# Rounded fp32 products on TensorE: the moving operand read, and the result written, in 64-byte pieces from two halves by turns, last piece first

## The chip, the cores and the metric

The kernel runs on one core of a Trainium2 chip. The metric is the device time in microseconds of one execution; less is better. Nothing else runs on the chip's other cores.

## What is computed

Two small language-model blocks are run one after the other on one sequence of 256 tokens with 1024 features, everything in float32 by the reference. Cut to its products:

```python
# first model, one layer
proj = rmsnorm(x) @ w_in[l]                  # 1024 x 5632: gates, values, convolution
o    = hgrn2_chunkwise(q, k, log_f, v)       # recurrence in chunks of 64 tokens, 8 heads
x    = x + (g_a * (y_a @ w_branch_hg[l]) + g_b * (y_b @ w_branch_conv[l])) @ w_out[l]
x    = x + peer_ffn(rmsnorm(x), ...)         # 128 x 128 single-neuron experts, top 16 of 8 heads
# second model, two layers
x = x + swiglu(rmsnorm(x), w_gate, w_up, w_down)    # 1024 -> 2816 -> 1024, four of these
x = x + even_mixer(...)                      # stick-breaking attention and pooling
x = x + odd_mixer(...)                       # block attention, 16 heads
out = rmsnorm(x)
```

The PEER layer is done densely: all 16384 experts are streamed as 128 slabs of `u` and 128 of `v`, and a table of gates `G` picks those that count.

## The kernel before, in words

Activations lie feature by token: 128 features on the partitions, eight such tiles (`KT = 8`), 256 tokens along the free dimension (`T = 256`). Weights come from HBM as slabs of 128 x 1024 fp32 (512 KB), one DMA each, into a ring of four (`RING = 4`).

A weight or an activation in fp32 is split in two rounded parts, `hi` (the value rounded to the type float32r) and `lo` (the rest, rounded too). ScalarE casts `w_hi` from `raw` (L715) and VectorE subtracts to get `w_lo` (L1219). A product then is three rounded products that accumulate in one PSUM bank: hi·hi, hi·lo and lo·hi. These are the "rounded products". Unrounded fp32 products remain in the first four slabs, in the early part of the expert scores (`early_scores`, L2370s), in the gates (`weights`, L2444) and in attention.

Every product is issued through the helper `mm` (L2029, the call at L2030), so almost all rows of the profile bear L2030, and the tile names tell them apart. In such a row `acc<-w_hi,mid_hi` means: result to `acc`, then the moving operand, then the stationary one or the reverse, as the program's names are sorted; the shape at the end is that of the moving operand. Each product carries its own load of the stationary 128 x 128 block (PEld rows).

The rounded products are issued at these places:

- `three` (L2035): the three products for one 128 x 128 block of a weight, 256 moving columns. Used by `project` (L2067), by the branch stage and by the down projection of the feed-forward blocks (`acc` rows).
- `wide` (L2057): for one slab, eight products with 512 moving columns (256 of `h_hi` and 256 of `h_lo`, 8 KB apart in a partition, in one pass against `w_hi`) and then eight with 256 columns against `w_lo`. Results go to a bank of `front`.
- `first_two` (L2086): the first two slabs of a stage, by turns as the activations come.
- `project_tokens` (L2104): here the weight moves, as two runs of 128 columns from neighbouring ring slots, 4 KB apart.
- the seeded `drain` (L2198 to L2206): the value side of the PEER layer, 12 products per slab with 512 moving columns of a weight, into the four banks of `acc`.

In `mlp` (L2152) the work goes in steps. A step of the PEER layer is one `wide` and one seeded `drain`; a step of a feed-forward block is two `wide` (gate and up) and one `drain` of 24 products through `three`. The front of step s is issued before the drain of step s - 1, so the activation function of a step is done by ScalarE and VectorE while TensorE works on the next front. The order is written out by hand on every engine; semaphores (`lo_ready`, `mid_lo_ready`, `scaled_ready`, `slab_used`) join them.

In the buffers `w_hi`, `w_lo`, `h_parts`, `mid_hi` and `mid_lo` every block that a product reads begins at a multiple of 512 bytes from the start of `raw`. `y_hi` and `y_lo`, the operands of three output projections, lie in the arena and begin 288 bytes past such a multiple.

Of the kernel before, what the change touches and what calls it, by code (L numbers as in the profile page):

```python
# [28 lines left out]
P = 128  # L29
T = 256  # L30
D = 1024
KT = D // P
# [15 lines left out]
RING = 4  # L48
# [76 lines left out]

GATES_AT = 10
LOOP_STEPS = NKEYS - EARLY

N_MIXC = P * (2 + len(LEVELS)) + T
N_ATTC = P * 2 + 3 * P + 3 * P + 4 * T  # L130
# [62 lines left out]
def build(nc, stream, x_in, cols_in, ones_in, keys_in, wpool_in, mixc_in, attc_in, out):  # L193
# [49 lines left out]
    def pair_buf(c, tt):  # L243

        return tile[:, 2 * (c // 2 % 2) + tt, :]
# [5 lines left out]
    with ExitStack() as ctx:  # L251
# [7 lines left out]
        w_hi = sb("w_hi", W_HI, [RING, D], F32R)  # L259
        w_lo = sb("w_lo", W_LO, [RING, D], F32R)  # L260
        h_parts = sb("h_parts", H_HI, [2, KT, T], F32R)
        assert H_LO == H_HI + KT * T
        h_hi, h_lo = h_parts[:, 0, :, :], h_parts[:, 1, :, :]
# [115 lines left out]
        banks = acc[:, :, :].rearrange("p (b a) t -> p b (a t)", b=4)  # L379
# [1648 lines left out]
        def _(pe):  # L2028
            def mm(out, lhsT, rhs, start, stop, **kw):  # L2029
                return nc.tensor.matmul(out, lhsT, rhs, start=start, stop=stop, **kw)  # L2030

            def wait_slab(n, turn=None, per=0):
                pe.wait_ge(lo_ready, n + 1 if turn is None else turn * per + (n + 1))

            def three(out, s, c, r_hi, r_lo, start, stop, **kw):  # L2035

                hi, lo = w_hi[:, s, c:c + P], w_lo[:, s, c:c + P]
                mm(out, hi, r_hi, start, False, **kw)
                mm(out, hi, r_lo, False, False, **kw)
                return mm(out, lo, r_hi, False, stop, **kw)  # L2040
# [16 lines left out]
            def wide(bank, slot):  # L2057

                for k in range(KT):
                    mm(bank, w_hi[:, slot, k * P:(k + 1) * P], h_parts[:, :, k, :], k == 0, False,  # L2060
                       skip_group_check=True)
                for k in range(KT):
                    ins = mm(bank[:, 0:T], w_lo[:, slot, k * P:(k + 1) * P], h_hi[:, k, :], False, k == KT - 1,
                             skip_group_check=True)
                return ins

            def project(name, i, n, hi, lo, lows=None, ks=range(KT), parts={}, sum_of=None):  # L2067
# [18 lines left out]
            def first_two(outs, n, q_, together):  # L2086

                wait_slab(n + 1)
                for k in range(KT):
                    pe.wait_ge(nh_hi, 8 * q_ + k + 1)  # L2090
                    for f, out in enumerate(outs):
                        s, c = (n + f) % RING, k * P
                        mm(out, w_hi[:, s, c:c + P], h_hi[:, k, :], k == 0 and not (f and together), False,
                           skip_group_check=True)
                        mm(out, w_lo[:, s, c:c + P], h_hi[:, k, :], False, False, skip_group_check=True)
                for f, out in enumerate(outs):
                    for k in range(KT):
                        if f == 0:
                            pe.wait_ge(nh_lo, 8 * q_ + k + 1)
                        ins = mm(out, w_hi[:, (n + f) % RING, k * P:(k + 1) * P], h_lo[:, k, :], False,  # L2100
                                 k == KT - 1, skip_group_check=True)
                    ins.then_inc(slab_used, 1)

            def project_tokens(name, i, c, n, hi, lo):  # L2104

                j = tile_at[name] + i
                if c == 0:

                    free_tile(j)
                    free_tile(j + 1)  # L2110
                elif c >= 4:
                    pe.wait_ge(tile_read["act"], reads("act", j - 3))
                wait_slab(n + 1)
                s = n % RING
                assert s % 2 == 0
                for tt in range(TT):
                    o = pair_buf(c, tt)
                    for k in range(KT):
                        a, b = hi[:, k, tt * P:(tt + 1) * P], lo[:, k, tt * P:(tt + 1) * P]
                        w = [part[:, s:s + 2, k * P:(k + 1) * P] for part in (w_hi, w_lo)]  # L2120
                        mm(o, a, w[0], k == 0, False)
                        mm(o, b, w[0], False, False)
                        ins = mm(o, a, w[1], False, k == KT - 1)
                ins.then_inc(slab_used, 2)
# [27 lines left out]
            def mlp(n0, steps, fronts_, done, seeded, banks_done, q=None, more=0, late_sum=False):  # L2152
# [39 lines left out]
                def drain(s, n, turn=None, turns=0, last=False, used=1):  # L2192

                    S0 = done + s
                    wait(turn, turns, mid_lo_ready, S0 + 1)
                    wait_slab(n, turn, turns * per_step)
                    begin = s == 0 and not seeded and turn is None
                    for b in range(4 if seeded else 0):  # L2198

                        a, c = [part[:, s % 2, b // 2 * P:(b // 2 + 1) * P] for part in (mid_hi, mid_lo)]  # L2200
                        hi, lo = [part[:, n % RING, b % 2 * D // 2:(b % 2 + 1) * D // 2] for part in (w_hi, w_lo)]
                        mm(banks[:, b, :], a, hi, False, False, skip_group_check=True)
                        mm(banks[:, b, :], c, hi, False, False, skip_group_check=True)
                        ins = mm(banks[:, b, :], a, lo, False, False, skip_group_check=True)
                        if last:
                            ins.then_inc(bank_done, 1)  # L2206
                    for m in range(0 if seeded else KT):

                        ins = three(acc[:, m, :], n % RING, m * P, mid_hi[:, s % 2, :], mid_lo[:, s % 2, :],
                                    begin and m % 2 == 0, False, skip_group_check=True)  # L2210
                        if last and m % 2:

                            ins.then_inc(bank_done, 1)
                    if not last:
                        ins.then_inc(slab_used, used)
                    else:
                        pe.wait_ge(bank_done, banks_done + 4)
                        pe.sem_inc(slab_used, 1)

                feed(0, n0)  # L2220
                n = n0 + fronts_
# [7 lines left out]
                if q == 2:  # L2229

                    for tt in range(TT):
                        pe.wait_ge(token_diag_ready, tt + 1)
                        ins = mm(tile[:, 2, tt * P:(tt + 1) * P], ones, final_diag[:, tt, :], True, True)
# [71 lines left out]
            n = first["w_in"]  # L2305
            for i in range(44):
                if i in (MIX_V, MIX_V + 2):
                    project_tokens("w_in", i, i - MIX_V, n + i, h_hi, h_lo)
                elif i < PLAIN:
                    free_tile(i)  # L2310
                    pe.wait_ge(landed[i], 16)
                    for k in range(KT):
                        if i == 0:
                            pe.wait_ge(h0_by["dve" if k & 2 else "act"], k // 4 * 2 + k % 2 + 1)
                        ins = mm(tile_buf(i), raw[:, i, k * P:(k + 1) * P], h0[:, k, :], k == 0, k == KT - 1)
# [9 lines left out]
                if i == FIRST_LEVEL + 18:  # L2325
# [3 lines left out]
                    for pair in range(HEADS // 2):  # L2329
                        ins = outputs(vv, pair, fr[:, pair, :],  # L2330
                                      lambda h: (S[:, h % 2, h // 2, :], S_off[:, h % 2, h // 2, :],
                                                 S[:, 2 + h % 2, h // 2, :]))
# [10 lines left out]
            n = first["branch"]  # L2343
# [10 lines left out]
            n = first["w_out"]  # L2354
            for m in range(8):
                project("w_out", m, n + m, h_hi, h_lo)
            if "peer" in first:
# [29 lines left out]
                n = first["wquery"]  # L2387
# [334 lines left out]
```

## Time and profile before

| | |
|---|---|
| median of 3 runs | 2041.25 us |
| lowest, highest | 2041.19, 2041.49 us |
| span of the profiled execution, first to last instruction | 2039.6 us |
| PE (products) busy | 2005.6 us, 98% |
| PEld (weight loads) busy | 1822.9 us, 89% |
| DVE, ACT, POOL busy | 1508.3, 1123.1, 59.9 us |
| mean granted clock of TensorE | 0.998 |
| DMA share of 16 engines, queue 1 | 52.5% |

For the profiled execution the profile gives the span; the timed runs are 1.6 to 1.9 us above it, which is what lies around it.

How to read it: PE is busy nearly all the time, but the duration of a product in a row includes a pipelined end that overlaps the next product. So the cost of one product is not its duration but the distance from its start to the start of the next one, and that is read from the timeline or from a run of products in the chain of work (its time divided by its count). Unrounded fp32 products show as two records each. The granted clock is 1.00 in every stretch used below, that is 2.4 GHz.

### The profile page before, as it was taken

What the parts mean: (1) busy time and instruction counts of PE and PEld (TensorE: products, weight loads), DVE (VectorE), ACT (ScalarE), POOL (GpSimd) and SP (SyncE); (2) the same over time, 40 slices, a digit from 0 to 9 for tenths busy, and PEclk for the clock granted to TensorE, in tenths of its full rate; (3) what the DMA queues carried; (4) which work ended last, traced back from release to release, by engine and by line L of the source; (5) the groups of instructions that cost most, each with busy time, mean ns of one, the idle gap of its engine ahead of it and who ended that gap; (6) DMA issues with size and microseconds to landing.
All of it is one profiled execution on the core that took longest, in us unless ns stands there. A gap on an engine that the chain in (4) does not pass through costs nothing.

```text
span 2039.6 us, 37233 instructions
## 1 busy us (share of the span) xinstructions
PE 2005.6 (98%) x13232; PEld 1822.9 (89%) x13232; DVE 1508.3 (74%) x2564; ACT 1123.1 (55%) x1835; POOL 59.9 (3%) x40
## 2 busy tenths in 40 slices
PE   7999999999999999999999999999999999999998
PEld 6999999988888888888888999999999999999998
DVE  5868898877777777777777667776667667957666
ACT  5445537965555555555555555755555555655554
POOL 0000430000000000000000000000000000000000
PEclk9999999999999999999999999999999999999999
DMA  6445543055565666655665555455555555445553
GB/s 214 135 135 190 205 142 104 24 174 187 189 192 192 187 189 192 191 189 187 206 231 173 187 186 174 135 169 188 187 186 178 185 185 186 156 143 177 185 188 111
DMA packets 101466, 353.73 MB, mean 173 GB/s; under 512 B 11392, under 2 KB 16640, under 8 KB 101120
## 3 DMA queue, kind: packets, MB, share of 16 engines
q1 hardware_dynamic: 100944, 350.13, 52.5%
q10 hardware_dynamic: 432, 2.36, 0.3%
q8 instruction: 62, 1.02, 0.2%
q14 instruction: 28, 0.23, 0.0%
HBM read 348.77 MB, written 3.67 MB: 173 GB/s over the span
## 4 chain that ended last, share of the span: by engine, by line
PE 90%; DVE 7%; ACT 2%; issue 1%; DMA 0%; SPq 0%; DVEq 0%; ACTq 0%
PE front L2030 38%; PE acc L2030 35%; PE tile L2030 16%; DVE w_lo L1219 2%; ACT w_hi L715 1%; DVE rstd L1241 1%; ACT h_parts L741 0%; DMA raw<-stream 0%; PE front L2587 0%; DVE cand L1688 0%; DVE h_parts L1248 0%; DVE sq L1230 0%; DVE conv L1573 0%; DVE rest L1657 0%; DVE top_i L1653 0%
## 5 line engine op out<-in xcount | busy, mean ns | idle before, releaser
L1219 DVE TENSOR_TENSOR w_lo<-raw,w_hi 128x1024 fp32r<-128x1024 f32 x612 | 747.0, 1223 | 85.4 <-ACT w_hi L715 84.9
L715 ACT CAST w_hi<-raw 128x1024 fp32r<-128x1024 f32 x628 | 654.3, 1044 | 137.6 <-PE tile L2030 60.8
L2030 PE MATMUL front<-h_parts,w_hi 128*128 128x512 f32 (+1 forms) x2432 | 586.4, 377 | 4.2 <-ACT h_parts L741 2.5
L2030 PEld LDWEIGHTS front<-h_parts,w_hi 128*128 128x128 f32 x2432 | 436.5, 189 | 80.2 <-issue 2.4
L2030 PE MATMUL front<-h_parts,w_lo 128*128 128x256 f32 x2272 | 337.2, 282 | 0.0
L2030 PEld LDWEIGHTS front<-h_parts,w_lo 128*128 128x128 f32 x2272 | 318.8, 190 | 20.6
L2030 PE MATMUL tile<-h_parts,w_hi 128*128 128x256 f32 x1344 | 247.8, 286 | 5.1 <-DVE w_lo L1219 2.6
L2030 PEld LDWEIGHTS tile<-h_parts,w_hi 128*128 128x128 f32 x1344 | 209.5, 192 | 8.2 <-issue 4.9
L1304 DVE TENSOR_TENSOR scaled<-front,scaled 128x512 f32<-128x512 f32 x76 | 52.6, 692 | 215.1 <-ACT scaled L779 215.1
L2030 PE MATMUL acc<-w_hi,mid_hi 128*128 128x512 f32 x512 | 200.9, 392 | 2.1 <-DVE mid_lo L1793 1.7
L783 ACT ACTIVATE scaled<-scaled 128x256 f32<-128x256 f32 x188 | 78.6, 418 | 223.4 <-DVE scaled L1307 116.6
L2030 PE MATMUL acc<-w_hi,mid_lo 128*128 128x512 f32 x512 | 200.5, 392 | 0.0
L2030 PE MATMUL acc<-mid_hi,w_hi 128*128 128x256 f32 x704 | 199.2, 283 | 0.0
L2030 PE MATMUL acc<-mid_lo,w_hi 128*128 128x256 f32 x704 | 199.2, 283 | 0.0
L2030 PE MATMUL acc<-mid_hi,w_lo 128*128 128x256 f32 x704 | 199.2, 283 | 0.0
L2030 PE MATMUL acc<-w_lo,mid_hi 128*128 128x512 f32 x512 | 199.2, 389 | 0.0
L2030 PE MATMUL tile<-h_parts,w_lo 128*128 128x256 f32 x672 | 188.0, 283 | 0.0
L2030 PEld LDWEIGHTS acc<-mid_hi,w_hi 128*128 128x128 f32 x704 | 135.2, 192 | 0.0
L2030 PEld LDWEIGHTS acc<-mid_lo,w_hi 128*128 128x128 f32 x704 | 135.2, 192 | 0.0
L2030 PEld LDWEIGHTS acc<-mid_hi,w_lo 128*128 128x128 f32 x704 | 135.2, 192 | 0.0
L777 ACT COPY scaled<-front 128x256 f32<-128x256 f32 x108 | 40.2, 372 | 163.7 <-PE front L2030 163.6
L2030 PEld LDWEIGHTS tile<-h_parts,w_lo 128*128 128x128 f32 x672 | 128.7, 192 | 0.0
(324 smaller groups left out, 2519.5 us busy)
## 6 DMA issues: line engine op xcount, KB each, us to landing
raw<-stream SPq DMA_DIRECT2D x632, 512.0 KB, 3.7
early_u<-stream SPq DMA_DIRECT2D x20, 512.0 KB, 3.6
early_activations<-early_out SPq DMA_DIRECT2D x20, 128.0 KB, 3.5
scaled<-early_activations SPq DMA_DIRECT2D x10, 128.0 KB, 4.0
x<-x_t SPq DMA_DIRECT2D x2, 512.0 KB, 5.3
keysT<-keys_t ACTq DMA_DIRECT2D x1, 1024.0 KB, 6.3
attc<-attention_constants ACTq DMA_DIRECT2D x1, 1024.0 KB, 7.1
out_t<-h SPq DMA_DIRECT2D x4, 256.0 KB, 2.4
```

The lines of the kernel that those rows point to most:

```text
L715: nc.scalar.copy(w_hi[:, s, :], raw[:, s, :]).then_inc(hi_ready, 1)
L777: nc.scalar.copy(scaled[:, k, 0:T], fronts[:, k, T:2 * T]).then_inc(lows_out, 1)
L783: nc.scalar.activation(scaled[:, k, 0:T], scaled[:, k, 0:T], func).then_inc(gate_ready, 1)
L1219: nc.vector.tensor_tensor(w_lo[:, s, :], raw[:, s, :], w_hi[:, s, :].bitcast(F32), ALU.subtract).then_inc(lo_ready, 1)
L1241: nc.vector.reciprocal(rstd[:, :], rstd[:, :]).then_inc(rstd_ready, 1)
L1304: nc.vector.tensor_tensor(to, fronts[:, :, 0:T], to, ALU.add).then_inc(parts_added, 1)
L2030: return nc.tensor.matmul(out, lhsT, rhs, start=start, stop=stop, **kw)
```

## The change

A constant `PIECE = 16` (16 fp32 values, 64 bytes) and a helper `pieces` are added, and the rounded products pass their result and their moving operand through it. The helper cuts the free dimension in two halves, takes pieces of 16 elements from the two halves by turns, and begins with the last piece of each half. A 2-D operand (one run of 256 or 512 elements) is halved in the middle; an operand that has two runs already (`h_parts[:, :, k, :]`, two ring slots) keeps them as its halves. Result and moving operand are cut alike, so each column still meets its own place in PSUM. The stationary operand is not touched. The pattern of a product with 256 columns is then 8 x 2 x 16, that of one with 512 columns 16 x 2 x 16.

The change moves no instruction: on every engine the same instructions stand in the same order, with the same waits; only the patterns of the products differ. Unrounded products keep their patterns.

```diff
+PIECE = 16
@@ (in the tensor engine's block)
+            def pieces(ap):
+
+                if len(ap.shape) == 2:
+                    ap = ap.rearrange("p (a c i) -> p c a i", a=2, i=PIECE)
+                else:
+                    ap = ap.rearrange("p a (c i) -> p c a i", i=PIECE)
+                return ap[:, ::-1, :, :]
...
             def three(out, s, c, r_hi, r_lo, start, stop, **kw):
 
                 hi, lo = w_hi[:, s, c:c + P], w_lo[:, s, c:c + P]
+                out, r_hi, r_lo = pieces(out), pieces(r_hi), pieces(r_lo)
                 mm(out, hi, r_hi, start, False, **kw)
...
             def wide(bank, slot):
 
                 for k in range(KT):
-                    mm(bank, w_hi[:, slot, k * P:(k + 1) * P], h_parts[:, :, k, :], k == 0, False,
+                    mm(pieces(bank), w_hi[:, slot, k * P:(k + 1) * P], pieces(h_parts[:, :, k, :]), k == 0, False,
                        skip_group_check=True)
                 for k in range(KT):
-                    ins = mm(bank[:, 0:T], w_lo[:, slot, k * P:(k + 1) * P], h_hi[:, k, :], False, k == KT - 1,
-                             skip_group_check=True)
+                    ins = mm(pieces(bank[:, 0:T]), w_lo[:, slot, k * P:(k + 1) * P], pieces(h_hi[:, k, :]), False,
+                             k == KT - 1, skip_group_check=True)
...
             def project_tokens(name, i, c, n, hi, lo):
...
-                    o = pair_buf(c, tt)
+                    o = pieces(pair_buf(c, tt))
...
-                        w = [part[:, s:s + 2, k * P:(k + 1) * P] for part in (w_hi, w_lo)]
+                        w = [pieces(part[:, s:s + 2, k * P:(k + 1) * P]) for part in (w_hi, w_lo)]
...
             def drain(s, n, turn=None, turns=0, last=False, used=1):
...
-                        hi, lo = [part[:, n % RING, b % 2 * D // 2:(b % 2 + 1) * D // 2] for part in (w_hi, w_lo)]
-                        mm(banks[:, b, :], a, hi, False, False, skip_group_check=True)
-                        mm(banks[:, b, :], c, hi, False, False, skip_group_check=True)
-                        ins = mm(banks[:, b, :], a, lo, False, False, skip_group_check=True)
+                        hi, lo = [pieces(part[:, n % RING, b % 2 * D // 2:(b % 2 + 1) * D // 2])
+                                  for part in (w_hi, w_lo)]
+                        o = pieces(banks[:, b, :])
+                        mm(o, a, hi, False, False, skip_group_check=True)
+                        mm(o, c, hi, False, False, skip_group_check=True)
+                        ins = mm(o, a, lo, False, False, skip_group_check=True)
```

The three products of `first_two` are wrapped in the same way.

## Rows read from the trace of the kernel before

**Rows 1.** the page, busy line of the tensor engine and the chain of work

```profile
PE 2005.6 (98%) x13232; PEld 1822.9 (89%) x13232; DVE 1508.3 (74%) x2564; ACT 1123.1 (55%) x1835; POOL 59.9 (3%) x40
...
PE 90%; DVE 7%; ACT 2%; issue 1%; DMA 0%; SPq 0%; DVEq 0%; ACTq 0%
PE front L2030 38%; PE acc L2030 35%; PE tile L2030 16%; DVE w_lo L1219 2%; ACT w_hi L715 1%; DVE rstd L1241 1%; ACT h_parts L741 0%; DMA raw<-stream 0%; PE front L2587 0%; DVE cand L1688 0%; DVE h_parts L1248 0%; DVE sq L1230 0%; DVE conv L1573 0%; DVE rest L1657 0%; DVE top_i L1653 0%
```

**Rows 2.** groups by form, PE: shape xcount | busy us, mean ns | idle

```profile
L2030 PE MATMUL front<-h_parts,w_hi 128*128 128x512 f32 x2112 | 526.6, 391 | 1.6 <-DVE scaled L1362 1.5
L2030 PE MATMUL front<-h_parts,w_lo 128*128 128x256 f32 x2272 | 337.2, 282 | 0.0
L2030 PE MATMUL tile<-h_parts,w_hi 128*128 128x256 f32 x1344 | 247.8, 286 | 5.1 <-DVE w_lo L1219 2.6 <-ACT h_parts L741 2.0 <-DVE kk L1271 0.5
L2030 PE MATMUL acc<-w_hi,mid_hi 128*128 128x512 f32 x512 | 200.9, 392 | 2.1 <-DVE mid_lo L1793 1.7 <-DVE mid_lo L1330 0.5
...
L2030 PE MATMUL acc<-mid_hi,w_hi 128*128 128x256 f32 x704 | 199.2, 283 | 0.0
...
L2030 PE MATMUL tile<-h_parts,w_lo 128*128 128x256 f32 x672 | 188.0, 283 | 0.0
...
L2030 PE MATMUL front<-h_parts,w_hi 128*128 128x256 f32 x320 | 59.8, 287 | 2.5 <-ACT h_parts L741 2.5
```

**Rows 3.** timeline of PE, peer loop: start us, duration us, what

```profile
601.67 1.98 PE L2030 MATMUL front<-h_parts,w_hi 128*128 128x512 f32 x8
603.49 1.11 PE L2030 MATMUL front<-h_parts,w_lo 128*128 128x256 f32 x8
604.44 0.40 PE L2030 MATMUL acc<-w_hi,mid_hi 128*128 128x512 f32 x1
...
607.18 1.98 PE L2030 MATMUL front<-h_parts,w_hi 128*128 128x512 f32 x8
```

**Rows 4.** chain of work, first feed-forward block: start us, us, what

```profile
1116.45 5.59 PE front L2030 x32
1122.04 2.88 PE acc L2030 x24
```

**Rows 5.** chain of work, unrounded fp32 products of the choice stage

```profile
333.00 0.87 PE acc L2030 x4
333.87 0.89 PE tile L2030 x8
```

**Rows 6.** timeline of all engines, the same peer step, products beside weight loads

```profile
604.67 0.40 PE L2030 MATMUL acc<-w_hi,mid_lo 128*128 128x512 f32 x1
604.67 0.19 PEld L2030 LDWEIGHTS acc<-w_lo,mid_hi 128*128 128x128 f32 x1
...
604.91 0.39 PE L2030 MATMUL acc<-w_lo,mid_hi 128*128 128x512 f32 x1
...
605.83 0.39 PE L2030 MATMUL acc<-w_hi,mid_hi 128*128 128x512 f32 x1
```

**Rows 7.** timeline of PE, end of w_o and start of the next block

```profile
1348.80 0.28 PE L2030 MATMUL tile<-y_hi,w_lo 128*128 128x256 f32 x1
...
1349.98 0.28 PE L2030 MATMUL front<-h_parts,w_hi 128*128 128x256 f32 x1
...
1352.49 0.28 PE L2030 MATMUL front<-h_parts,w_lo 128*128 128x256 f32 x1
```

**Rows 8.** timeline of all engines, next peer step

```profile
608.49 0.42 DVE L1330 TENSOR_TENSOR mid_lo<-hid,mid_hi 128x256 fp32r<-128x256 f32 x1
...
609.95 0.40 PE L2030 MATMUL acc<-w_hi,mid_hi 128*128 128x512 f32 x1
```

**Rows 9.** windows: stretch, PE busy, PEld, DVE, ACT, POOL, PEclk, DMA share, GB/s

```profile
0.00:111.00 111.00, 96.80 (x812) 91.14 (x814) 81.08 (x141) 53.22 (x71) 0.20 (x4) 1.00 0.50 169
...
438.00:1007.00 569.00, 569.00 (x2895) 486.28 (x2894) 431.92 (x621) 307.39 (x516) 0.00 (x0) 1.00 0.60 191
...
1095.00:1262.00 167.00, 167.00 (x1123) 154.48 (x1122) 111.22 (x144) 87.22 (x122) 0.00 (x0) 1.00 0.58 191
```

More of the change, by code:

```diff
@@ L2092, in first_two @@
                         s, c = (n + f) % RING, k * P
-                        mm(out, w_hi[:, s, c:c + P], h_hi[:, k, :], k == 0 and not (f and together), False,
+                        mm(pieces(out), w_hi[:, s, c:c + P], pieces(h_hi[:, k, :]), k == 0 and not (f and together),
+                           False, skip_group_check=True)
+                        mm(pieces(out), w_lo[:, s, c:c + P], pieces(h_hi[:, k, :]), False, False,
                            skip_group_check=True)
-                        mm(out, w_lo[:, s, c:c + P], h_hi[:, k, :], False, False, skip_group_check=True)
                 for f, out in enumerate(outs):
@@ L2099, in first_two @@
                             pe.wait_ge(nh_lo, 8 * q_ + k + 1)
-                        ins = mm(out, w_hi[:, (n + f) % RING, k * P:(k + 1) * P], h_lo[:, k, :], False,
-                                 k == KT - 1, skip_group_check=True)
+                        ins = mm(pieces(out), w_hi[:, (n + f) % RING, k * P:(k + 1) * P], pieces(h_lo[:, k, :]),
+                                 False, k == KT - 1, skip_group_check=True)
                     ins.then_inc(slab_used, 1)
```

## The prediction

> **What bounds the kernel now.** First the busy line and the chain of work on the page [rows 1]: PE is busy 98% of the span, and 90% of the chain that ended last is PE, on `front`, `acc` and `tile`. All other engines together hold less than a tenth of it. So what one product costs from start to start is what the kernel costs. The windows show where this holds strictly [rows 9]: in the PEER loop (438 to 1007 us) and the first feed-forward block PE is busy 100%, at a granted clock of 1.00, that is 2.4 GHz, while DVE is at 76% and 67% and the DMA engines at 0.60 and 0.58. Only the first 111 us have real holes (96.8 of 111 us busy).
>
> Then I counted the products that the change touches, in the groups by form [rows 2]. With 512 moving columns: 2112 in `wide`, and three groups of 512 in the seeded drain, of which one row is shown: 3648. With 256 columns: 2272 + 1344 + 672 + 320, three `acc` groups of 704 (one row is shown), and 1056 in smaller groups not shown (three of 192 for `y`, 256 and 128 for `project_tokens`, 64 and 32 for odd ones): 7776.
>
> Then their distances. In the PEER loop eight `wide` products take 603.49 - 601.67 = 1.82 us, 227.5 ns each; the eight short ones 0.95 us, 119 ns each; the twelve of the drain 607.18 - 604.44 = 2.74 us, 228 ns each [rows 3]. In the feed-forward loop 24 products with 256 columns take 2.88 us, exactly 120 ns each, and 16 + 16 take 5.59 us [rows 4]: (5.59 - 16 x 0.120) / 16 = 229 ns for the long ones. At 2.4 GHz and a column per clock, 512 columns are 213.3 ns and 256 are 106.7 ns. Both are missed by the same 13 to 15 ns per product. Over 3648 + 7776 = 11424 products that is about 155 us, and the question is whether the order in which the columns are read has a hand in it.
>
> **Why I think it has.** Three readings. (a) The extra is absent where the moving operand is read at half the pace. An unrounded fp32 product with 256 columns stands as two records [rows 5]: four records in 0.87 us, 217 ns each, which at two clocks per column is 213.3 ns plus 4 ns. Its weight load is the same 128 x 128 fp32 block. So swapping the weights does not by itself cost 13 ns. (b) The extra depends on when the product runs. The same form of product in the same drain needs 232 ns in its early part (604.67 to 605.83 us, five products) and 225 ns in its later part (605.83 to 607.18, six), read to 0.01 us, with a weight load beginning together with each product [rows 3, 6]. The early ones come behind a run of short products, where weight loads are dense. A fixed cost would not drift. (c) It depends on where the operand lies. With `y`, 288 bytes off the 512-byte grid, ten products take 1349.98 - 1348.80 = 1.18 us, 118 ns; then with `h_parts`, on the grid, 21 take 2.51 us, 119.5 ns [rows 7]. That is small, but it is the right kind of dependence. All three fit a collision of two reads of the same memory: the next weights (128 columns, 512 bytes per partition) and the moving columns. A load's block and the moving operand begin on the same grid. [...]
>
> [...]
>
> **The change part by part.** No instruction, wait or transfer is added, removed or moved, so the sum has two terms.
>
> Long products: from 228 ns [rows 3] down to at best 217 ns, what 512 clocks of streaming with a weight load beside them cost without the collision [rows 5]. 3648 x 11 ns = 40 us. The other end is a loss, below.
>
> Short products: from 120 ns down to 112 ns. Here streaming is not the only floor: each needs a weight load of its own. The nearest rows with one load per 107 ns of streaming are the unrounded products with 128 columns, eight records in 0.89 us, 111 ns each [rows 5]; I take 112. 7776 x 8 ns = 62 us. If only arithmetic held, 106.7 ns, it would be 13 x 7776 = 101 us, which bounds it from below.
>
> The sum is 102 us. Against it stands what PE would wait for instead. In the first 111 us the 812 records come in bursts between DVE's `w_lo` and ScalarE's work, DVE 81.1 of 111 us busy; I count nothing of their 6.5 us (812 x 8 ns). In the loops the cover is measured: `mid_lo` ends at 608.49 + 0.42 = 608.91 us and the drain that reads it starts at 609.95 [rows 8], a slack of 1.04 us, while the front before it gets shorter by 8 x 11 + 8 x 7 = 0.14 us. A PEER step of 5.51 us [rows 3] would become about 5.25 us; DVE's 76% becomes 80%, the DMA share 0.60 becomes 0.63 [rows 9]. Nothing becomes late there. For waits at the joints between stages, where activations end and norms begin, I take off another 5% of the remaining 96 us. That leaves 91 us. The profiled span is 2039.6 us, so 1948.6, and with the 1.65 us by which the median of 2041.25 lies above the span: 1950 us.
>
> What a piece's end costs the address side can't be read directly. The nearest row: `wide` reads two runs of 256 columns 8 KB apart, the drain one run of 512, and they cost 227.5 and 228 ns [rows 3]. So one run's end costs less than about 1 ns; by 32 pieces (16 in a short product) that bound is 3648 x 32 + 7776 x 16 = 241,000 ends, anything from 0 to 240 us. I take 0, since the one end that is measured shows nothing.
>
> **The rivals.**
>
> One class only (1990 to 2003 us). Either long products fall to 217 and short ones stay at the pace of their weight loads, -40 us, or short ones fall to 113 and long ones stay, since their second half has no load beside it: -54 us. With 5% off, 2003 or 1990 us. For it: the exact 120 of rows 4 looks like a fixed period, as of a load. Against it: (c).
>
> No change (2041 us). The 13 ns belong to the form float32r, whatever the order. For it: the two very different layouts in rows 3 cost the same. Against it: the drift in (b).
>
> Slower. The mechanism: a jump every 64 bytes, in the read or in the write to PSUM, costs a clock of 0.42 ns, which decides as soon as it is not hidden by the stalls that are there now. 241,000 x 0.42 ns = 101 us, 2141 us; if the short products hide it beneath their weight loads, 3648 x 32 x 0.42 = 49 us remain, 2090 us. Worse, the two reads could go side by side on the same piece and block each other for the whole load, which has no upper bound that a row gives short of doubling. For it: nothing in the trace jumps so often, so nothing rules it out. Against it: the one jump in rows 3 is free.
> [...]
>
> That the change doesn't do what it says: the pattern could be merged to a contiguous one. A reversed step can't be merged, so I leave it no chance of its own.
>
> **How the numbers follow.** Both classes gain, 1950 us: 0.38, its own range 1925 to 1975. One class: 0.25. No change: 0.13. Slower: 0.24, of which a third lies under 2085 us. What this kernel's timing can tell from no change is about 0.2%, 4 us. Faster 0.63, same 0.13, slower 0.24. The range 1915 to 2085 us holds all but the tail of the slower cases and a few hundredths below, where the short products would come near 107 ns.
>
> **What would show it.** In the profile after: 24 `acc` products of a feed-forward drain in 2.7 us in place of 2.88, the PEER drain's twelve in 2.60 in place of 2.74, no drift from early to late in a drain, the PEER step at 5.25 us; PE still 97% busy or more, with waits for `w_lo` or `mid_lo` not grown beyond 5 us. The forecast is wrong if the long products stay at 228 ns, or if the short stay at 120 (one class), and wrong in sign if the twelve take more than 2.74 us. If the products shorten and the time does not, the cover was misjudged, and waits of PE for DVE will show it.

## The result and the profile after

| | before | after |
|---|---|---|
| median | 2041.22 us | 2063.76 us |
| lowest, highest | 2041.04, 2041.49 us | 2062.92, 2064.58 us |
| span of the profiled execution | 2039.6 us | 2062.6 us |

The ratio is 1.011, 95% interval 1.0096 to 1.0124: the changed kernel is 22.5 us slower. The forecast was 91 us faster.

The page of the changed kernel, in the parts that answer to [rows 1]; the rounded products now stand at L2032:

```profile
PE 2029.0 (98%) x13232; PEld 1827.9 (89%) x13232; DVE 1508.8 (73%) x2564; ACT 1122.5 (54%) x1835; POOL 59.7 (3%) x40
...
PE 89%; DVE 7%; ACT 2%; issue 1%; DMA 0%; SPq 0%; DVEq 0%; ACTq 0%
PE front L2032 39%; PE acc L2032 35%; PE tile L2032 15%; DVE w_lo L1221 2%; ACT w_hi L717 1%; DVE rstd L1243 1%; ACT h_parts L743 0%; DMA raw<-stream 0%; PE front L2601 0%; DVE cand L1690 0%; DVE x L1410 0%; DVE h_parts L1250 0%; DVE sq L1232 0%; DVE conv L1575 0%; DVE rest L1659 0%
```

TensorE is busy 23.4 us longer and the span is 23.0 us longer, while the chain has the same shape. So no new wait made the loss: the products themselves became dearer.

The timeline of TensorE in the PEER loop, answering to [rows 3] (start, duration, what):

```profile
600.18 2.03 PE L2032 MATMUL front<-h_parts,w_hi 128*128 128x512 f32 x8
602.05 1.12 PE L2032 MATMUL front<-h_parts,w_lo 128*128 128x256 f32 x8
603.01 0.40 PE L2032 MATMUL acc<-w_hi,mid_hi 128*128 128x512 f32 x1
...
605.81 2.03 PE L2032 MATMUL front<-h_parts,w_hi 128*128 128x512 f32 x8
```

Eight `wide` products take 602.05 - 600.18 = 1.87 us, 234 ns each (227.5 before), eight short ones 0.96 us, 120 ns each (119 before), the twelve of the drain 2.80 us, 233 ns (228 before). A step is 5.63 us, it was 5.51. Over the loop's 108 steps that alone is 13 us.

The chain of work in the first feed-forward block, answering to [rows 4]:

```profile
1208.10 5.67 PE front L2032 x32
1213.77 2.89 PE acc L2032 x24
```

A step takes 8.56 us where it took 8.47; the four blocks have 88 of them, about 8 us. The other side shows in the timeline at the end of `w_o`, answering to [rows 7]: the first and the last of a stretch of 13 starts, all with `y` as the moving operand.

```profile
1364.27 0.28 PE L2032 MATMUL tile<-y_hi,w_lo 128*128 128x256 f32 x1
...
1365.63 0.28 PE L2032 MATMUL tile<-y_hi,w_lo 128*128 128x256 f32 x1
```

Twelve products in 1.36 us are 113 ns each, where 118 stood before. With `y`, 288 bytes off the grid, the change is a gain; with all operands that lie on the grid it is a loss. The 576 products of `y` give back only 1.7 us, by the starts of the same products in the two traces: 192 of them take 0.8 us less in each of two projections and 0.1 us less in the third. 13 + 8 - 2 = 19 us. Of the remaining 4 us, 1.4 are in the drains at the end of the PEER layer and the rest in the projections.

### The profile page after: what moved, and what is told of

The parts are those of the page before. It is cut to its first block, busy times and chain, and to the rows that moved or that the text cites. A ratio compares the mean times of both kernels' runs of the same rounds, so it can differ in the third digit from the quotient of the medians.

```text
span 2062.6 us, 37233 instructions
## 1 busy us (share of the span) xinstructions
PE 2029.0 (98%) x13232; PEld 1827.9 (89%) x13232; DVE 1508.8 (73%) x2564; ACT 1122.5 (54%) x1835; POOL 59.7 (3%) x40
## 4 chain that ended last, share of the span: by engine, by line
PE 89%; DVE 7%; ACT 2%; issue 1%; DMA 0%; SPq 0%; DVEq 0%; ACTq 0%
PE front L2032 39%; PE acc L2032 35%; PE tile L2032 15%; DVE w_lo L1221 2%; ACT w_hi L717 1%; DVE rstd L1243 1%; ACT h_parts L743 0%; DMA raw<-stream 0%; PE front L2601 0%; DVE cand L1690 0%; DVE x L1410 0%; DVE h_parts L1250 0%; DVE sq L1232 0%; DVE conv L1575 0%; DVE rest L1659 0%
## 5 line engine op out<-in xcount | busy, mean ns | idle before, releaser
L2032 PE MATMUL front<-h_parts,w_hi 128*128 128x512 f32 (+1 forms) x2432 | 596.2, 381 | 4.4 <-ACT h_parts L743 2.9
L2032 PEld LDWEIGHTS front<-h_parts,w_hi 128*128 128x128 f32 x2432 | 435.8, 188 | 89.0 <-issue 2.4
L2032 PEld LDWEIGHTS front<-h_parts,w_lo 128*128 128x128 f32 x2272 | 320.7, 189 | 24.1
L2032 PE MATMUL front<-h_parts,w_lo 128*128 128x256 f32 x2272 | 340.1, 284 | 0.0
L2032 PE MATMUL tile<-h_parts,w_hi 128*128 128x256 f32 x1344 | 250.8, 287 | 5.1 <-DVE w_lo L1221 2.6
L2032 PEld LDWEIGHTS tile<-h_parts,w_hi 128*128 128x128 f32 x1344 | 210.5, 191 | 8.2 <-issue 4.9
L2032 PE MATMUL acc<-w_hi,mid_hi 128*128 128x512 f32 x512 | 202.4, 395 | 2.0 <-DVE mid_lo L1795 1.4
L2032 PE MATMUL acc<-w_lo,mid_hi 128*128 128x512 f32 x512 | 202.0, 395 | 0.0
L2032 PE MATMUL acc<-w_hi,mid_lo 128*128 128x512 f32 x512 | 201.6, 394 | 0.0
L2032 PE MATMUL acc<-mid_lo,w_hi 128*128 128x256 f32 x704 | 200.9, 285 | 0.0
L2032 PE MATMUL acc<-mid_hi,w_hi 128*128 128x256 f32 x704 | 199.3, 283 | 0.0
L2032 PE MATMUL acc<-mid_hi,w_lo 128*128 128x256 f32 x704 | 198.5, 282 | 0.0
L2032 PE MATMUL tile<-h_parts,w_lo 128*128 128x256 f32 x672 | 189.6, 285 | 0.0
L2032 PEld LDWEIGHTS acc<-mid_hi,w_lo 128*128 128x128 f32 x704 | 134.4, 191 | 0.0
L2032 PEld LDWEIGHTS acc<-mid_hi,w_hi 128*128 128x128 f32 x704 | 133.8, 190 | 0.0
L2032 PEld LDWEIGHTS acc<-mid_lo,w_hi 128*128 128x128 f32 x704 | 133.3, 189 | 0.0
L2032 PEld LDWEIGHTS tile<-h_parts,w_lo 128*128 128x128 f32 x672 | 128.2, 191 | 0.0
```

## The experiments

Two theories could have made this. **Place**: the moving read and the load of the next stationary block get in each other's way, and how much depends on where they stand to each other in memory and in time; the change is one more such arrangement. **Price per piece end**: each jump costs the same, wherever the operands lie. A third was that the write to PSUM pays.

**e1: products alone.** A kernel with no model in it: 66 groups of 32 products, one after the other, nothing beside them. It leaves out all of the reference's computation. Its core (`mov` and `wts` both begin on the grid; the groups differ in `N`, in the order and in an offset added to `mov`):

```python
for r in range(32):
    mm(pieces(b["both"][0:128, 0:512]), pieces(mov[:, r % 8 * 512:r % 8 * 512 + 512]),
       wts[:, r % 8 * P:r % 8 * P + 128], r)
```

> No model is run here: after loading and rounding some weights, TensorE issues 66 groups of 32 rounded products back to back, each group of one form (two of them bf16), and nothing else works beside them. In time order: for 256 and then for 512 moving columns, six orders at offset 0 (one run; two halves by turns, first piece first; one run of pieces, last first; both, which is the change; both on the read only; both on the write only). Then one run and the change's order with the moving operand shifted by 16 to 448 bytes against the 512-byte grid of the weights, then two more orders at 288 bytes, then stationary blocks of 64 and 32 columns, then bf16. Collision theory (the moving read and the next weight load share memory, and their relative place decides): with one run at offset 0 120 and 227 ns, with the change 121 and 233 ns, as in the two profiles; at 288 bytes the change gives 113 and under 228 ns, one run about 118; read only costs as both do, write only costs as one run does; with a stationary block of 32 columns the extra over 106.7 and 213.3 ns falls to a quarter. Rival, a price per piece end: the change is 5 ns dearer at every offset for 512 columns, 2 to 3 ns for 256, first piece first costs the same as last piece first, and a smaller stationary block changes nothing. Rival, the write to PSUM: write only costs as much as both, read only as little as one run.

The timeline of TensorE there. The name of the bank says the order: `contig` one run, `turns` halves by turns with the first piece first, `back` one run with the last piece first, `both` the change, `rdonly` and `wronly` the change on the read or on the write alone. The first twelve rows are the groups at offset 0; the four before the last have a stationary block of 32 columns, and the last holds 32 short and 32 long bf16 products.

```profile
34.42 4.00 PE L72 MATMUL contig<-mov,wts 128*128 128x256 f32 x32
38.26 4.00 PE L72 MATMUL turns<-mov,wts 128*128 128x256 f32 x32
42.10 3.94 PE L72 MATMUL back<-mov,wts 128*128 128x256 f32 x32
45.87 4.03 PE L72 MATMUL both<-mov,wts 128*128 128x256 f32 x32
49.73 4.02 PE L72 MATMUL rdonly<-mov,wts 128*128 128x256 f32 x32
53.59 4.01 PE L72 MATMUL wronly<-mov,wts 128*128 128x256 f32 x32
57.44 7.44 PE L72 MATMUL contig<-mov,wts 128*128 128x512 f32 x32
64.72 7.84 PE L72 MATMUL turns<-mov,wts 128*128 128x512 f32 x32
72.40 7.64 PE L72 MATMUL back<-mov,wts 128*128 128x512 f32 x32
79.87 7.63 PE L72 MATMUL both<-mov,wts 128*128 128x512 f32 x32
87.34 7.63 PE L72 MATMUL rdonly<-mov,wts 128*128 128x512 f32 x32
94.81 7.46 PE L72 MATMUL wronly<-mov,wts 128*128 128x512 f32 x32
102.11 37.72 PE L72 MATMUL contig<-mov,wts 128*128 128x256 f32 x320
...
355.46 3.80 PE L72 MATMUL contig<-mov,wts 128*32 128x256 f32 x32
359.10 3.90 PE L72 MATMUL both<-mov,wts 128*32 128x256 f32 x32
...
377.59 7.56 PE L72 MATMUL contig<-mov,wts 128*32 128x512 f32 x32
384.99 7.47 PE L72 MATMUL both<-mov,wts 128*32 128x512 f32 x32
392.30 10.57 PE L72 MATMUL bf<-mbf,wbf 128*128 128x256 bf16 x64
```

The distance of two rows divided by 32 is the cost of a product, the first few after a switch included. Short: `contig` 120, `turns` 120, `back` 118, `both` 121 ns. Long: `contig` 227.5, `turns` 240, `back` 233, `both` 233 ns. These are the numbers of the two kernels, without ScalarE, VectorE or DMA at work: the cause is inside TensorE's own reads. The two last forms part the read from the write: `rdonly` costs 233.4 ns (94.81 - 87.34) and `wronly` 228 (102.11 - 94.81). The write in pieces is free; the read in pieces is what costs. And `turns` and `back` have as many piece ends as `both`, yet `turns` costs 7 ns more in a long product and `back` 3 ns less in a short one: not a price per end.

Then the offsets. Rows of the same timeline in narrow windows, each inside one group; the cost is (duration - 0.28) / (count - 1) for 256 columns, with 0.39 for 512, since the row ends with the end of its last product. In this order: short products in one run at 64, 288 and 448 bytes and in the change's order at 288, then long products at 448 in one run and in the change's order.

```profile
113.77 3.45 PE L72 MATMUL contig<-mov,wts 128*128 128x256 f32 x29
...
124.80 3.70 PE L72 MATMUL contig<-mov,wts 128*128 128x256 f32 x30
...
136.61 2.88 PE L72 MATMUL contig<-mov,wts 128*128 128x256 f32 x24
...
162.82 3.34 PE L72 MATMUL both<-mov,wts 128*128 128x256 f32 x28
...
244.77 6.46 PE L72 MATMUL contig<-mov,wts 128*128 128x512 f32 x27
...
318.65 6.51 PE L72 MATMUL both<-mov,wts 128*128 128x512 f32 x28
```

These are 113, 118, 113, 113, 233.5 and 227 ns. So at 288 bytes the change beats one run by 5 ns, just as with `y`, and at 448 bytes the long products change sides: 227 ns with the change and 233 without, the reverse of offset 0. Over the ten offsets that were run, the change made short products cheaper at five and dearer at five; it made long ones dearer by 3 ns or more at three (16, 48 and 256 bytes) and cheaper by as much at four (32, 128, 384 and 448). So the order alone has no sign. The last part of the expectation failed: with a stationary block of 32 columns, a quarter of the load, short products in one run go to (359.10 - 355.46) / 32 = 114 ns, but long ones rise from 227 to (384.99 - 377.59) / 32 = 231 ns. What is paid does not go with the size of the load. In bf16 the extra is all but gone. The last 32 products, seen in a window of their own:

```profile
395.81 7.07 PE L72 MATMUL bf<-mbf,wbf 128*128 128x512 bf16 x32
```

The short ones take (395.81 - 392.30) / 32 = 110 ns, the long ones (7.07 - 0.39) / 31 = 215.5 ns. So 256 columns more take 106 ns, 2.4 columns per ns at a granted clock of 0.998. That is the rate that the prediction reckons with; at it 256 and 512 columns are 107 and 213 ns, and 2 to 3 ns a product are left over.

**e2, e3, e4: the change taken apart in the kernel**

```diff
 e2:-                return ap[:, ::-1, :, :]
    +                return ap
 e3:-                    ap = ap.rearrange("p (a c i) -> p c a i", a=2, i=PIECE)
    +                    ap = ap.rearrange("p (a c i) -> p a c i", a=2, i=PIECE)
    -                return ap[:, ::-1, :, :]
    +                return ap[:, ::-1, ::-1, :]
 e4:+                if int(np.prod(ap.shape[1:])) == 2 * T:
    +                    return ap
```

> The change with its reversal undone: two halves by turns, first piece first. Collision theory: the time moves by more than 5 us from the changed kernel's 2063.8, since the moving read now runs with or against the weight load in another way; which way is open, 2045 to 2110 us. Price per piece end: the same as the changed kernel, 2064 us within 3 us.

> The change with its turns undone: one run (or first the second half, then the first), pieces of 64 bytes, last piece first. Price per piece end: 2064 us, as many ends as in the change. Collision theory: not 2064 us; if loads begin at the far end, the two reads start on the same side and the faster overtakes at once, so that it is the nearest to the kernel before, 2035 to 2050 us.

> The change for the products with 256 moving columns alone; those with 512 keep one run or two. By the two profiles the long products lost 17.4 us in all and the short ones 6.5 us, so both theories that take a cost per product expect 2041.2 + 6 = 2047 us (2044 to 2050). If what a short product costs depends on how the long ones before it leave the engines in step, as the collision theory allows, it is off that by more than 3 us.

| | median us | ratio to before, 95% interval |
|---|---|---|
| e2, first piece first | 2086.1 | 1.0219 (1.0201 to 1.0236) |
| e3, no turns | 2049.3 | 1.0038 (1.0024 to 1.0052) |
| e4, short products only | 2049.5 | 1.0039 (1.0024 to 1.0053) |

All three lie in their ranges. (At which end of its block a load begins, which the expectation of e3 supposes, no run shows.) The same number of 64-byte ends gives 2049 us (e3), 2064 us (the change) or 2086 us (e2). One price for every end is refuted. (The 17.4 and 6.5 us in the expectation of e4 are sums over the distances of all long and of all short products in the two traces.) The short products account for 8 of the 22.5 us, the long ones for the rest.

**e5: addresses.** The same kind of kernel, with the stationary operand moved too.

> Again no model, only 51 groups of 32 rounded products back to back with nothing beside them. In time order, for 256 and then 512 columns: one run and then the change's order, each with moving and stationary operand shifted against the 512-byte grid by (0,0), (0,64), (64,64), (128,64), (0,448), (448,448) and (448,0) bytes. Collision theory, if the place of moving against stationary operand counts: (64,64) and (448,448) cost what (0,0) costs, (128,64) what 64 cost in the run before (113.3 ns short, 228.9 long in one run), (0,64) what 448 cost (113.3 and 233.3). If only the address of the moving operand counts, (0,64) is as (0,0), 120 and 227 ns. Then, again for 256 and 512: the same moving block each time, the same stationary block each time, both the same, a moving operand that reads one 64-byte piece again and again, and the change's order with pieces of 32, 128 and 256 bytes. If a floor of 113.3 and 226.7 ns belongs to the form float32r alone, the repeated piece keeps it; if it is a collision of successive pieces it falls to 107 to 110 or rises. Price per piece end: pieces of 32 bytes cost 240 ns or more for 512 columns, pieces of 256 bytes 228. Last, 128 and 384 columns (floor in proportion: 384 gives 170 ns or more), every second element, and the two runs 8 KB apart that the 512-column products of the kernel read, in both orders at 0, 64 and 448 bytes (as one operand of 512 columns each).

By a slip of mine the groups meant for the change's order in its first part were issued in one run, so they only repeat the ones before them. Narrow windows again, all in one run: short products with (moving, stationary) at (448, 0) bytes, then long ones at (0, 0), (0, 64), (64, 64), (0, 448), (448, 448) and (448, 0).

```profile
57.93 3.70 PE L75 MATMUL contig<-mov,wts 128*128 128x256 f32 x30
...
88.75 6.97 PE L75 MATMUL contig<-mov,wts 128*128 128x512 f32 x30
...
95.79 7.39 PE L75 MATMUL contig<-mov,wts 128*128 128x512 f32 x31
...
103.72 6.77 PE L75 MATMUL contig<-mov,wts 128*128 128x512 f32 x29
...
117.66 7.26 PE L75 MATMUL contig<-mov,wts 128*128 128x512 f32 x31
...
125.22 7.00 PE L75 MATMUL contig<-mov,wts 128*128 128x512 f32 x30
...
132.76 6.93 PE L75 MATMUL contig<-mov,wts 128*128 128x512 f32 x29
```

The long ones cost 227, 233, 228, 229, 228 and 234 ns. With the moving operand left alone and only the stationary one moved, 227 became 233; with both moved together it went back. On the 512-byte grid the pairs (0, 64) and (448, 0) have the same distance, and they cost the same; so do (0, 448) and (128, 64), whose row of 229 ns is not shown. So for a long product it is the place of the one to the other that counts, and the partner of the moving read is the weight load: its address alone was worth 6 ns. For a short one that is not all. The first row is 118 ns for the pair (448, 0), where e1 gave 113, and all four unequal pairs cost 118 here: the short products missed their forecast of 113 ns. In e5 the moving buffer lies 4 KB further up than in e1; whether that makes the difference, or one pair can settle at two levels, these groups do not tell.

The change's order with pieces of 32, 128 and 256 bytes, 512 columns:

```profile
248.10 7.97 PE L75 MATMUL back<-mov,wts 128*128 128x512 f32 x31
...
256.16 7.50 PE L75 MATMUL back<-mov,wts 128*128 128x512 f32 x31
...
264.17 6.51 PE L75 MATMUL back<-mov,wts 128*128 128x512 f32 x28
```

253, 237 and 227 ns, beside 233 for 64 bytes. Pieces of 256 bytes are free and those of 128 dearer than those of 64, which no price per end gives. And the whole group that reads one 64-byte piece over and over, in the unfiltered timeline:

```profile
240.12 7.91 PE L75 MATMUL spare<-mov,wts 128*128 128x512 f32 x32
247.86 23.04 PE L75 MATMUL back<-mov,wts 128*128 128x512 f32 x96
```

(247.86 - 240.12) / 32 = 242 ns. Reading less memory is slower. No group with 512 columns went below 227 ns, so whether that much belongs to the number format in any case stays open; what lies above it depends on which addresses are read in which order.

**e6 to e9: the same order at another place**

```diff
-H_HI = 3 * RING * D
+H_HI = 3 * RING * D + 16        # e6; + 112 in e7, e8, e9 (448 bytes)
-COLS = MID + 5 * 2 * T
+COLS = MID + 5 * 2 * T + 112    # e6; + 16 in e7, e8, e9
```

e6 and e9 are the kernel before with this shift, e7 is the changed kernel with it, e8 has the change for the long products alone.

> The kernel before, without the change, with h_parts and mid (and what lies with them) moved 64 bytes up; all later buffers move by 512 bytes and keep their place on the grid. Collision theory, by relative place: short products fall from 120 to 113.3 ns (7200 of them, -45 us with a little lost to waits), wide to 229 ns (+3 us), the PEER drain, whose stationary operand moved against its moving one, to 233 ns (+8 us): 2007 us (1998 to 2020). Price per piece end or per product: addresses don't matter, 2041 us.

> The changed kernel with the same buffers moved 448 bytes up. Collision theory: short products 117.3 ns (-2.7 and more on 7200, -19 us), long ones 226.7 (wide) and 228.3 ns (drain) in place of 233: the change is no loss at this place: 2017 us (2005 to 2030). Price per piece end: 2064 us as without the shift.

> The change for the products with 512 columns alone, buffers moved 448 bytes up, short products in one run. Collision theory: short 113.3 ns (-45 us), wide 226.7, drain 228.3 ns: 1993 us (1985 to 2005), faster than either kernel. Price per piece end: 2041 + 17 = 2058 us.

> The kernel before, in its own order, with h_parts and mid 448 bytes up: the missing fourth corner beside before, after and e7. Place theory: short products 113 to 115 ns (-40 us), wide 233 ns (+9 us), PEER drain 229 ns (0), some 7 us lost to waits as in e8: 2017 us (2008 to 2028). Against e7 (2028) that would say that the change loses about 10 us at this place too. Rival, the order has a merit of its own at a shifted place: slower than e7's 2028 us.

| median us | on the grid | 448 bytes up |
|---|---|---|
| order of before | 2041.3 | 2020.8 (e9), ratio 0.9902 (0.9885 to 0.9918) |
| change on long products | not run | 2026.1 (e8), ratio 0.9925 (0.9909 to 0.9942) |
| the change | 2063.8 | 2028.4 (e7), ratio 0.9936 (0.9919 to 0.9952) |

The two columns are the result of this study: moving two buffers by 448 bytes, with no instruction changed, is worth 20 us without the change and 35 us with it, as much as the change itself. The change loses at both places, 22.5 us at the one and 7.6 at the other. e7 and e9 came out within their ranges. e6 (2035 us, 2028 to 2038 over six runs, ratio 0.9963, 0.9951 to 0.9976) and e8 did not: they are 28 and 33 us slower than forecast. Summed over the starts in their traces, against the kernel before, the long products of e6 cost 12 us more, as forecast, but the short ones gave back 19 us and not 45; in e8 the short ones gave back 40 us, and the long ones, forecast at no loss, cost 16 us more. For e6 the chain of work shows part of it, in two feed-forward blocks of one execution:

```profile
1205.93 2.72 PE acc L2030 x24
...
1571.40 2.83 PE acc L2030 x24
```

The same 24 products in the same order take 2.72 us in one block, 113 ns each, and 2.83 us in another, 118 ns. The first block stays at 113 ns from its third drain on, the other three at 118 in all their drains, and every block goes through the same buffers and ring slots. So short products at the same addresses can settle at two levels. What decides between them, no run shows. For e8, a feed-forward step (first row two `wide`, second row the drain) beside that of e9:

```profile
1205.12 5.60 PE front L2032 x32
1210.72 2.72 PE acc L2032 x24
```

```profile
1204.91 5.55 PE front L2030 x32
1210.45 2.72 PE acc L2030 x24
```

The drains are at 113 ns in both. The two `wide` take 5.60 us with the change and 5.55 without, although the groups run alone in e5 (two runs 8 KB apart, at 448 bytes) had 227 ns for the change against 233. Steady groups of one form tell the level of a long steady stretch, not that of eight products behind a run of short ones.

**e10, e11, e12**

```diff
 e10:-MID = H_LO + KT * T
     +MID = H_LO + KT * T + 112
     -COLS = MID + 5 * 2 * T
     +COLS = MID + 5 * 2 * T + 16
 e11:-PIECE = 16
     +PIECE = 64
 e12 (e9, and in wide, called with cut = fronts_ == 1, for the first eight products):
     +                    if cut:
     +                        out, moving = pieces(out), pieces(moving)
```

> The kernel before with mid alone 448 bytes up and h_parts where it was. Place theory: only the products with mid change, 2112 short ones of the feed-forward drains from 120 to 113.3 ns (-14 us) and 1536 of the PEER drain to 229 ns (+1 us): 2028 us (2023 to 2034), and the projections stay at 120 ns. If what counts is the place in memory as a whole and not the pair, 2041 us.

> The change with pieces of 256 bytes (PIECE = 64), all else as in the change, same halves, same reversal. By the groups run alone (226.7 ns long, 119.9 short) it costs nothing: 2041 us (2037 to 2045). Price per piece end: a quarter of the ends, a quarter of the loss, 2047 us.

> A version meant to beat both kernels: buffers 448 bytes up, the change's order in the first eight products of wide in the PEER layer alone, one run or two everywhere else. From e8: PEER drain from 233 to 229 ns (-6 us), feed-forward wide from 237 to 233 ns (-5 us): 2015 us (2006 to 2022).

e10: 2030.4 us, ratio 0.9946 (0.993 to 0.9963), as the place theory had it: only the products with `mid` moved, and the 24 products of a feed-forward drain take 2.74 us in place of 2.88. e11: 2041.26 us, ratio 1.000 (0.999 to 1.0009): the change in larger pieces, with its turns and its reversal, is free. e12: 2017.15 us, ratio 0.9884 (0.9868 to 0.9901), the fastest here. Its PEER step in the chain of work (`wide`, then the drain):

```profile
602.04 2.75 PE front L2030 x16
604.79 2.75 PE acc L2030 x12
```

and that of e9, with the same buffers in the same place:

```profile
598.46 2.78 PE front L2030 x16
601.24 2.75 PE acc L2030 x12
```

The only part that differs between the two kernels is this `wide`: 2.75 us with the change, 2.78 in one run. Over 108 steps that is 3 us, and e12 is 3.6 us faster than e9. So in this stretch, at this place, the order of the change is a gain. The page of e12:

```profile
span 2014.5 us, 37233 instructions
...
PE 1975.7 (98%) x13232; PEld 1785.5 (89%) x13232; DVE 1506.5 (75%) x2564; ACT 1123.4 (56%) x1835; POOL 59.8 (3%) x40
```

PE's busy time fell by 2005.6 - 1975.7 = 29.9 us and the span by 2039.6 - 2014.5 = 25.1 us. So 4.8 us, about a sixth of what the products gave, were waited away.

## Why the prediction was wrong

- **That the products bound the kernel, and their counts**: right. The span grew by 23.0 us and TensorE's busy time by 23.4. **The cover** could not be tested by a change that made the products dearer. e12 tests it: it lost a sixth of its gain to waits, where the prediction took off 11 of 102 us.
- **That the read order has a hand in the cost, through the weight load**: right, and e1 (233 ns with the read alone in pieces, 228 with the write alone), e5 (stationary operand moved alone, 227 to 233 ns) and e6 to e9 show it. Readings (b) and (c) were the right ones to make. But the 225 ns at the end of (b), read to 0.01 us, is the 227 ns of a steady group: the drain had already come down to the lowest level that any run showed.
- **The step that failed** was the sign. Readings (a) to (c) vary the pace, the time and the place of the moving read, none its order, so that the new order would take the extra away was my estimate: no run shows the -11 and -8 ns a product that the sum took for it. In fact no order that was tried at offset 0 made long products cheaper than one run does (227 ns, e1), so no reordering that was run could win there, and the change moved them to 233.
- **The size of the terms**: the floors were 217 and 112 ns, taken from unrounded products, whose moving read goes at half the pace (217 ns for 256 columns in [rows 5], where e1's bf16 takes 110). The runs showed none below 113 and 227 ns in a steady group, in any order at any place. The long term was forecast at -11 ns a product, -40 us in all, and came out at +5 ns, +17 us; the short one at -8 ns, -62 us, and came out at +1 ns, +6.5 us.
- **Reading (a)** concluded from the unrounded products that all of the 13 ns could go. Half of it in a short product, and all of it in a long one, stayed in every group that was run. That reading compared two paces, not two orders.
- **The rivals**: "slower" had the right sign with 0.24, but its price, 49 to 101 us, came from another mechanism (a clock per jump; e2, e3 and e11 refute it). The same rival also named the two reads blocking each other; that is nearer to what e1 and e5 show (233 ns beside 227 by order or by address, 242 with one 64-byte piece read again and again), and it had no price. "No change" was 22.5 us off. That the stated range reached to 2085 us, and so held the time, is due to that rival alone, and is luck: the summed forecast missed by 114 us.
- **Small slips in the sums**: 2041 + 101 is 2142 us, and 20 long products at 11 ns with 8 short ones at 7 make the PEER step 5.23 us. Neither bears on the result.
- **The write to PSUM**, which the rival "slower" also charged for its jumps: it pays nothing. e1 with the write alone in pieces costs 228 ns beside 227.5.

What stays open is the layout behind it: which addresses share what, and why the same short products settle at two levels. The runs show the levels, not the circuit.

## What to carry to other kernels

When a product costs more than its columns and the extra drifts or changes with the operand, try addresses before orders: a shift of two buffers against the weights changes no instruction, and here gave 20 us at 448 bytes (e9) and 6 at 64 (e6). Measure such a thing with groups of products run alone before changing a whole kernel, read and write apart; and don't infer the sign from the cause: that two reads get in each other's way does not say which order helps. A steady group still doesn't tell the level that a short run of products reaches between others (e8: 5.60 us for two `wide` with the change, 5.55 without, where the groups had 227 ns against 233), so the last word is the kernel's.

## What the runs showed of the hardware

- Rounded fp32 products with 128 stationary columns cost more than their columns, by the order and the place of the read. In steady groups with pieces of 64 bytes or more, each read once, 256 columns took 113 to 121 ns and 512 columns 227 to 240 (e1, e5), where the same columns in bf16 took 110 and 215.5 (e1).
- For 512 columns in one run the distance of moving and stationary operand on the 512-byte grid told the cost in all seven pairs of e5: 227 or 228 ns at distance 0, 229 at 64, 233 or 234 at 448.
- A result written in 64-byte pieces in two halves, last first, costs nothing (e1 at offset 0: 120 and 228 ns).
- At offset 0, moving reads in pieces of 256 bytes cost nothing beyond one run, pieces of 32 bytes 253 ns for 512 columns, and one 64-byte piece read again and again 242 ns (e5).
- Rounded products with 128 moving columns, each with its own load of 128 stationary columns, followed each other every 110 ns in a steady group: 32 of them from 270.75 to 274.27 us in e5.
- The same 24 short products at the same addresses took 2.72 us in one block and 2.83 us in another of one execution (e6).
